# A chunked RWKV-7 recurrence with the tokens of both heads of a pair on one partition half

**Profiler page.** The page is one execution under the profiler, slowest core; times in us unless marked ns, Lnnn a source line. Parts: engine busy times, 40 slices in busy tenths (PEclk is TensorE's granted clock), DMA queues, the critical chain, the costliest instruction groups (busy, mean ns, idle before and its releaser), DMA issues.

```text
span 2132.3 us, 37963 instructions
## 1 busy us (share of the span) xinstructions
PE 2030.2 (95%) x15476; PEld 1130.2 (53%) x15476; DVE 1169.5 (55%) x2398; ACT 637.8 (30%) x1500; POOL 207.8 (10%) x331
## 2 busy tenths in 40 slices
PE   8999999888888988999988999999999999999999
PEld 6445656778886874444444444444444444444443
DVE  4375654466654557866466544545463636363626
ACT  5004552333432226666644122111111110102020
POOL 3000000344431002121111000000000000000000
PEclk9999999999998988999999999999999999999999
DMA  7001113101024611000063500111111111111102
GB/s 221 0 0 30 30 31 103 53 4 24 4 63 121 189 34 38 6 11 6 4 209 127 182 35 6 40 40 40 40 40 40 40 40 40 40 40 46 42 32 84
DMA packets 96909, 115.80 MB, mean 54 GB/s; under 512 B 32252, under 2 KB 68029, under 8 KB 96671
## 3 DMA queue, kind: packets, MB, share of 16 engines
q1 hardware_dynamic: 90718, 101.82, 15.2%
q10 hardware_dynamic: 4480, 7.34, 1.2%
q0 software_dynamic: 1536, 4.20, 0.6%
HBM read 104.75 MB, written 12.64 MB: 55 GB/s over the span
## 4 chain that ended last, share of the span: by engine, by line
PE 87%; DVE 5%; ACT 4%; issue 3%; DMA 1%; ACTq 0%; POOL 0%; POOLq 0%; DVEq 0%
PE psum L1452 81%; PE psum L2095 2%; ACT arena L1322 1%; PE psum L1979 1%; PE psum L2152 1%; ACT arena L1308 1%; DVE arena L2767 1%; DVE arena L2793 1%; PE psum L1818 0%; PE psum L1537 0%; ACTq L1273 0%; PE psum L2279 0%; DVE psum L2764 0%; PE psum L2092 0%; PE psum L1858 0%
## 5 line engine op out<-in xcount | busy, mean ns | idle before, releaser
L1452 PE MATMUL psum<-arena 64*64 64x64 f32 (+13 forms) x12520 | 1805.7, 346 | 69.7 <-issue 27.5
L1452 PEld LDWEIGHTS psum<-arena 64*64 64x64 f32 (+5 forms) x12520 | 918.6, 151 | 841.3 <-issue 664.4
L2950 DVE TENSOR_TENSOR arena<-arena,psum 128x512 f32<-128x512 f32 x51 | 35.1, 688 | 318.6 <-PE psum L1452 318.6
L1425 ACT ACTIVATE arena<-psum 128x512 f32<-128x512 f32 x51 | 30.3, 594 | 437.4 <-PE psum L1452 344.7
L1414 ACT ACTIVATE arena<-arena 128x512 f32<-128x512 f32 x64 | 40.2, 628 | 274.2 <-DVE arena L2964 168.0
L1308 ACT ACTIVATE arena<-psum 128x512 f32<-128x512 f32 (+1 forms) x148 | 80.7, 596 | 69.7 <-PE psum L2095 61.1
L2767 DVE TENSOR_REDUCE arena<-psum 128x1 f32<-128x640 f32 (+7 forms) x128 | 84.6, 703 | 15.1 <-PE psum L1452 13.5
L1322 ACT ACTIVATE arena<-psum,arena 128x640 f32<-128x640 f32 (+7 forms) x128 | 88.9, 703 | 11.4 <-DVE arena L2767 11.2
L2612 DVE TENSOR_TENSOR arena<-arena,psum 128x256 f32<-128x256 f32 x130 | 49.6, 418 | 71.0 <-PE psum L1452 71.0
L2095 PEld LDWEIGHTS psum<-ident,arena 128*128 128x128 f32 x528 | 58.4, 144 | 46.1 <-issue 22.4
L2095 PE MATMUL psum<-ident,arena 128*128 128x128 f32 x528 | 74.8, 286 | 3.0 <-DVE arena L2793 1.9
(11 more groups left out here) (322 smaller groups left out, 1816.6 us busy)
## 6 DMA issues: line engine op xcount, KB each, us to landing
arena<-in_w_up_dram SPq DMA_DIRECT2D x7, 2048.0 KB, 8.3
arena<-in_w_down_dram SPq DMA_DIRECT2D x7, 2048.0 KB, 7.7
arena<-in_cache_slc_kv_dram SPq DMA_DIRECT2D x96, 128.0 KB, 2.4
arena<-in_cache_cmp_kv_dram SPq DMA_DIRECT2D x72, 128.0 KB, 3.4
arena<-in_x_prompt_dram SPq DMA_DIRECT2D x16, 512.0 KB, 13.1
arena<-in_cache_cmp_kv_dram ACTq DMA_DIRECT2D x56, 128.0 KB, 3.5
arena<-in_w_in_dram SPq DMA_DIRECT2D x13, 512.0 KB, 3.7
arena<-in_w_in_dram SPq DMA_DIRECT2D x2, 2048.0 KB, 19.1
```

The lines of the kernel that those rows point to most:

```text
L1452: return nc.tensor.matmul(out, lhsT, rhs, start=start, stop=stop)
```

**Starting point.**

| | before |
|---|---|
| median of 3 runs | 2127.61 us (2124.38 to 2128.75) |
| the profiled execution | 2133.89 us, span 2132.3 us |
| PE busy | 2030.2 us (95%) |
| weight loads busy | 1130.2 us (53%) |
| VectorE busy | 1169.5 us (55%) |
| ScalarE busy | 637.8 us (30%) |
| GpSimd busy | 207.8 us (10%) |
| chain that ended last | PE 87%, DVE 5%, ACT 4%, issue 3% |

**Computes.**

```python
def rwkv7_time_mix(zs, shift_prev, wkv0, v_first, lp):
    ...
    r_h, k_h, v_h, a_h, d_h = heads(r), heads(k), heads(v), heads(a), heads(decay)
    def step(S, inp):
        r_t, d_t, kk_t, a_t, k_t, v_t = inp
        sa = jnp.einsum('bhvk,bhk->bhv', S, -kk_t)
        S = S * d_t[:, :, None, :] + sa[..., None] * (kk_t * a_t)[:, :, None, :] + v_t[..., None] * k_t[:, :, None, :]
        return S, jnp.einsum('bhvk,bhk->bhv', S, r_t)
    ...
    S_T, ys = lax.scan(step, wkv0.astype(f32), (tm(r_h), tm(d_h), tm(kk), tm(a_h), tm(k_h), tm(v_h)))
    y = jnp.moveaxis(ys, 0, 1)
    mean = jnp.mean(y, axis=-1, keepdims=True)
    var = jnp.mean(jnp.square(y - mean), axis=-1, keepdims=True)
    y = (y - mean) * lax.rsqrt(var + GN_EPS) * lp['lnx_w'].reshape(N_HEADS_RWKV, HEAD_DIM) + lp['lnx_b'].reshape(N_HEADS_RWKV, HEAD_DIM)
    y = y + jnp.sum(r_h * k_h * lp['r_k'], axis=-1, keepdims=True) * v_h
    y = y.reshape(B, T, D_RWKV) * g
    return y, S_T, zs[:, -1], v_first
```

**Change tried.** Tokens of both heads of a pair now lie on one partition half, that of the pair's parity. Keys, values and gates are turned, and the state is read, with 128 rows and 128 columns for both heads; the state is kept as a block-diagonal 128x128 block for each pair, with zeros between heads. The lora rows that are not the gate's are set to zero. The score products of both kinds are made together and masked in two operations; the first blocks of the inversion go to the columns of the same two banks (0 and 7), behind the masked scores. The state products write both banks, and the addition and the decay of the state's diagonal blocks take four and two operations of VectorE. Outputs are turned with two transposes for four, and ScalarE copies values and gates at once. The removed functions of TensorE stand in full above, so for these the diff shows only the new lines and the ones kept; in x_product and tu_product only the indices change.

```diff
-        xsb = work(HP, CH)
-        amt = work(2, HP, CH)
-        wsb, nu, yc, bv = (work(HP, CH) for _ in range(4))
-        sqy = wsb
+        xsb = work(2, 2, CH)
+        amt = work(2, 2, 2, CH)
+        wsb, nu = (work(2, 2, CH) for _ in range(2))
+        yc, bv = (work(HP, CH) for _ in range(2))
+        sqy = wsb.rearrange("p j h c -> p (j h) c")
         ystat = work(2, HP)
-        st = work(HP, HD)
-        atrb_r = ring(HP, 2, CH)
-        gtrk_r = ring(HP, 2, CH)
-        vtok_r = ring(HP, CH)
-        gtok_r = ring(HP, CH)
-        tokbk_r = ring(2, HP, CH)
-        tu_r = ring(2, 2, 2, CH)
+        st = work(HP, P)
+        ag_r = ring(2, 2, 2, P)
+        vg_r = ring(2, HP, CH)
+        tokbk_r = ring(2, 2, P)
+        tu_r = [work(2, 2, 2, CH) for _ in range(2)]
...
+        HBANK = (0, 7)
...
             def rows_act(c):
-                act.wait_ge(sem("rw_vt"), 2 * c + 2)
+                act.wait_ge(sem("rw_vt"), c + 1)
                 if c >= 3:
                     act.wait_ge(sem("rw_yo"), c - 2)
-                nc.scalar.activation(vtok_r[c % 3], shaped(banks[7][:, 0:256], HP, CH), ACT.Copy)
-                nc.scalar.activation(gtok_r[c % 3], shaped(banks[7][:, 256:512], HP, CH), ACT.Copy).then_inc(sem("rw_vgsb"), 1)
+                nc.scalar.activation(vg_r[c % 3].rearrange("p a b c -> p (a b c)"), banks[6], ACT.Copy).then_inc(sem("rw_vgsb"), 1)
...
+            def rows_turned(c):
+                if c == 0:
+                    pe.wait_ge(*once("rw_st0"))
+                for hp in range(HP):
+                    j, t = divmod(hp, 2)
+                    mm(banks[6][HALVES[t], j * P:(j + 1) * P], ft[:, F_V + hp, cols(c)], ident)
+                for t in range(2):
+                    ins = mm(shaped(banks[6][HALVES[t], 256:512], 2, P), ft[:, F_L, cols(c)], shaped(lora, 2, 2, P)[:, :, t, :])
                 ins.then_inc(sem("rw_vt"), 1)
+            def scores(c):
+                if c == 0:
                     pe.wait_ge(*once("bonus_out"))
+                    pe.wait_ge(sem("f_mx"), UNITS)
+                for hp in range(HP):
+                    j, t = divmod(hp, 2)
+                    for w, slot in enumerate((F_BK0, F_K)):
+                        for h in range(2):
+                            ins = mm(shaped(banks[HBANK[h]][HALVES[t], (2 * w + j) * P:(2 * w + j + 1) * P], 2, CH),
+                                     ft[HALVES[h], slot + hp, cols(c)], prs(HALVES[h], hp, CH * c, CH))
+                ins.then_inc(sem("rw_prod"), 1)
+            def first_blocks(c):
+                pe.wait_ge(sem("rw_prod_sb"), 2 * c + 2)
+                for hp in range(HP):
+                    j, t = divmod(hp, 2)
+                    here, other = CROSSED[t]
+                    for h in range(2):
+                        pr, bk0 = ft[HALVES[h], F_PR0 + hp, cols(c)], ft[HALVES[h], F_BK0 + hp, cols(c)]
+                        mm(banks[HBANK[h]][here, 384 + j * CH:384 + (j + 1) * CH], pr, bk0)
+                        ins = mm(banks[HBANK[h]][other, 256 + j * CH:256 + (j + 1) * CH], bk0, pr)
+                ins.then_inc(sem("rw_ab"), 1)
+            def keys_turned(c):
+                for hp in range(HP):
+                    j, t = divmod(hp, 2)
                     for q, slot in enumerate((F_BK0, F_K)):
+                        ins = mm(banks[5][HALVES[t], (2 * q + j) * P:(2 * q + j + 1) * P], ft[:, slot + hp, cols(c)], ident)
+                ins.then_inc(sem("rw_tok"), 1)
...
+            def w_product(c):
                 if c == NCH:
                     pe.wait_ge(*once("rw_pssb"))
+                if c > 0:
                     pe.wait_ge(sem("rw_st_yc"), 2 * c)
+                pe.wait_ge(sem("rw_toksb"), min(c + 2, NCH + 1))
+                ag, vg = ag_r[c % 3], vg_r[c % 3]
+                for j in range(2):
+                    for t, (here, other) in enumerate(CROSSED):
+                        out = banks[5][other, j * P:(j + 1) * P]
+                        if c < NCH:
+                            mm(out, ft[:, F_PR0 + 2 * j + t, cols(c)], st[:, 2 * j + t, :], True, False)
+                        else:
+                            mm(out, pst[:, 2 * j + t, 0, :], ident, True, False)
+                    for h in range(2):
+                        for here, other in CROSSED:
+                            ins = mm(banks[5][other, j * P + h * CH:j * P + (h + 1) * CH], ag[here, h, 1, j, 0:CH],
+                                     vg[here, 0, 2 * j + h, :], False, h == 1)
+                ins.then_inc(sem("rw_w_u"), 1)
+            def u_product(c):
+                tu = tu_r[c % 2]
                 pe.wait_ge(sem("rw_wsb"), c + 1)
                 pe.wait_ge(sem("rw_t"), 2 * (lev0(c) + nlev(c)))
+                for h in range(2):
+                    for j in range(2):
+                        for here, other in CROSSED:
+                            ins = mm(banks[5][here, j * P + h * CH:j * P + (h + 1) * CH], tu[other, h, 0, j, :], wsb[other, j, h, :])
+                ins.then_inc(sem("rw_w_u"), 1)
...
+            def state_product(c):
+                tokbk, vg = tokbk_r[c % 3], vg_r[c % 3]
+                pe.wait_ge(sem("rw_nu"), c + 1)
+                if c + 2 <= NCH:
+                    pe.wait_ge(sem("rw_ab_sb"), 2 * (c + 2) + 2)
+                for j in range(2):
+                    for q, rows_ in enumerate((nu.rearrange("p j h c -> p j (h c)"), shaped(vg[:, 0].rearrange("p a b -> p (a b)"), 2, P))):
+                        for t, here in enumerate(HALVES):
+                            mm(banks[HBANK[t]][:, j * P:(j + 1) * P], tokbk[here, q, j, :], rows_[here, j, :], q == 0, q == 1)
...
+            def y_product(c, j):
+                ag, vg = ag_r[c % 3], vg_r[c % 3]
+                if j == 0:
+                    if c >= 1:
+                        pe.wait_ge(sem("rw_mixed"), c)
+                    if 0 <= c - 7 < DEC_B:
+                        pe.wait_ge(sem("s0_ready"), c - 6)
+                    if c + 2 <= NCH:
+                        pe.wait_ge(sem("rw_vgsb"), c + 3)
+                for t, here in enumerate(HALVES):
+                    out = banks[6][here, j * P:(j + 1) * P]
                     if c < NCH:
+                        mm(out, ft[:, F_R + 2 * j + t, cols(c)], st[:, 2 * j + t, :], True, False)
                     else:
+                        mm(out, pst[:, 2 * j + t, 1, :], ident, True, False)
+                for h in range(2):
+                    for here in HALVES:
+                        mm(banks[6][here, j * P + h * CH:j * P + (h + 1) * CH], ag[here, h, 0, j, CH:], nu[here, j, h, :], False, False)
+                    for here in HALVES:
+                        ins = mm(banks[6][here, j * P + h * CH:j * P + (h + 1) * CH], ag[here, h, 1, j, CH:],
+                                 vg[here, 0, 2 * j + h, :], False, h == 1)
+                if j == 1:
                     ins.then_inc(sem("rw_y"), 1)
             def outputs_turned(c):
                 pe.wait_ge(sem("rw_yo"), c + 1)
                 if c + 3 <= NCH:
                     pe.wait_ge(sem("rw_vgsb"), c + 4)
+                for j in range(2):
+                    ins = nc.tensor.transpose(banks[6][:, j * P:(j + 1) * P], yc[:, 2 * j:2 * j + 2, :].rearrange("p a b -> p (a b)"), ident)
                 ins.then_inc(sem("rw_yt"), 1)
...
@@ -1865,41 +1843,23 @@
                     x_product(n - 1, 0, 0)
                     x_product(n - 1, 0, 1)
                 if outer:
-                    w_ready(n - 2)
-                for hp in range(HP):
-                    if outer:
-                        w_product(n - 2, hp)
-                    if new:
-                        value_turned(n, hp)
+                    w_product(n - 2)
                 if chain:
                     tu_product(n - 1, 0, 0)
                     tu_product(n - 1, 0, 1)
-                if 0 <= n - 9 < DEC_B:
-                    sample_state_turned(n - 9)
                 if new:
-                    ar_ready(n)
-                    ar_product(n, 0)
-                    ar_product(n, 1)
+                    rows_turned(n)
                 if chain:
                     x_product(n - 1, 1, 0)
                     x_product(n - 1, 1, 1)
                 if new:
-                    ar_product(n, 2)
-                    ar_product(n, 3)
-                    gate_rows(n)
+                    scores(n)
                 if chain:
                     tu_product(n - 1, 1, 0)
                     tu_product(n - 1, 1, 1)
                 if outer:
-                    u_ready(n - 2)
-                for hp in range(HP):
-                    if new:
-                        b_product(n, hp)
-                        a_product(n, hp)
-                for hp in range(HP):
-                    if outer:
-                        u_product(n - 2, hp)
+                    u_product(n - 2)
                 if n - 2 == NCH:
                     sample_values()
@@ -1908,6 +1868,10 @@
```

(115 more changed lines are left out.)

169 lines of the change are left out of this document (45 added, 124 removed).

**Predicted.** TensorE was taken to bound the recurrence, busy 13.32 of 14.30 us a period. Its own work summed to 0; 1.5 us of stalls over 16 periods gave +24 us: 2150 us, range 2110 to 2172 us, slower 0.62.

**After the run.** The kernel now needs 1.4% more time.

| | before | after |
|---|---|---|
| median | 2128.18 us (2124.38 to 2129.27, 4 runs) | 2157.14 us (2156.37 to 2158.31, 4 runs) |
| ratio | | 1.0141 (95%: 1.0128 to 1.0153) |
| span of the profiled execution | 2132.3 us | 2156.7 us |
| PE busy, matmul instructions | 2030.2 us, 15476 | 2051.3 us, 14370 |
| VectorE busy | 1169.5 us | 1183.6 us |

The changed kernel is 1.41% slower by the ratio, 29 us between the medians, although TensorE has 1106 matmul instructions fewer. The profiled execution of before (2133.89 us) lies above its median, so that the two traces differ by 24.4 us only.

What follows compares the result with a forecast made beforehand.

Steps and rivals of the forecast that it cites:

- 1.5 us more a period, all of it waits: Recurrence: 1 us of stalls for the state plus 0.5 us for the blocks, over 16 periods: +24 us.
- The state wait: Recurrence: the next w product waits for VectorE's longer state update; 1 us of stalls a period.
- the 2.0 us predicted: VectorE's state update: four additions near 0.28 us and two multiplications near 0.45 us, so +1.1 us.
- The wait for the first blocks of the inversion: First blocks wait for both masked scores, the third level's subtraction for the blocks; 0.5 us of stalls a period.
- Wide products take as many columns, TensorE's own work comes out even: TensorE a period: +0.4 us for values and gates, -0.2 us for two transposes, -0.2 us of issue, together 0.
- The prediction's other rate: TensorE instruction starts where two quadrants have work: 51 take 1.63 us, 32 ns each.
- The values' lost interleaving: Values interleaved with w products on all quadrants would run alone; with gates through a zero half, +0.4 us a period.
- Fewer instructions: TensorE's issue idle time in the recurrence shrinks as a period falls from 238 to 208 matmuls; -0.2 us.
- The way in which the kernel could have ended faster: TensorE's instructions are the limit and stalls hide in them: -1.7 us a period, 2100 us; faster had chance 0.29.
- Its start, 14.3 us a period: Spacing of the recurrence's chunks before the change: (614.6 - 386.3) / 16 = 14.3 us.

**Why the prediction of a slower kernel was right, and which terms were wrong.**

The kernel became 1.41% slower, 2157.14 us for 2128.18 us; 2150 us were predicted, 2110 to 2172 us. The main cause is that TensorE needs more time for the wide products: in 14 steady periods of the recurrence its busy time went from 184.1 to 203.6 us, 1.4 us a period, with 474 instructions a period before and 417 after. Fewer instructions did take away its issue gaps, but the new order put waits for VectorE in their place, so that its idle time fell only from 25.6 to 22.2 us. Experiments took away both parts. With three orders of work changed and every product kept, the waits went (idle 1.1 us), the busy time stayed at 203.7 us, and the kernel took 1.0068 instead of 1.0141 of the time before. With the state products made as 64x64 blocks of one head, the busy time fell to 195.1 us and the kernel took 1.0096. Both together left 1.0028.

The forecast came out near by luck. It had 1.5 us more a period, all of it waits, and nothing for TensorE's own work; measured are 1.16 us (225.84 - 209.62 over 14 periods), which are 1.4 us of TensorE's work less 0.24 us of idle time, and 4.8 us more in the first two periods.

1. **The state wait was predicted at 1 us a period: right in kind, too high as a wait.** The six operations on the state took 1.01 + 0.85 us, near the 2.0 us predicted, where two took 0.42 + 0.52 us. The wait itself was 0.6 us, behind the mean of the outputs that follows the state. When the product that waits for both (the first one that reads the new state) waited for the state alone, about 12 us went (ratio 1.0086).

2. **The wait for the first blocks of the inversion was predicted at 0.5 us: too low.** The trace has 0.84 us behind the subtraction and 0.3 us behind the score masks in a period that it shows, 14.9 us in 14 periods, 1.1 us each. Moving blocks and their masking behind the third level of the inversion, and the first half of the outputs ahead of the state products, gained about 13 us (ratio 1.0078). The prediction summed 1.5 us of waits; the trace has 23.1 us in 14 periods, 1.65 us each. This sum was right because the two errors cancelled. Within the steady periods the gains add: 9.7 and 12.6 us alone, 21.1 us together.

3. **"Wide products take as many columns, TensorE's own work comes out even" was wrong.** The sum was +0.4 us for the products, -0.2 us for two transposes and -0.2 us for issue. Measured, the busy time rose from 13.1 to 14.5 us a period, and it was the same with the waits taken away, so it is no part of them. The part that a run isolates is the state product, 0.61 us a period (8.6 us of busy time in 14 periods, 9.6 us of the whole): by the code its columns are as many as before (8 products of 128, before 16 of 64), but each product occupies two of the array's four 64x64 quadrants instead of one, and half of what it makes is never read. The blocks that replaced it are no undoing of the change, as they are spread over all four quadrants, which the state products before were not. The Trainium skill, page "TensorE: Matmul & The Clock Gate", section "Part 3: Packing small matmuls", says that small matmuls on different tiles of the array run at the same time. By that the trace agrees: 44 instructions on all four quadrants started in 0.65 us, 15 ns apart, at over 200 ns each. The prediction's other rate, 32 ns where two quadrants have work, mixes widths: 16 of those 51 instructions have 128 columns and not 64.

4. **The values' lost interleaving, part of an estimated 0.4 us, is about 0.2 us.** Taken apart in the kernel before, it raised TensorE's busy time from 184.1 to 187.2 us in 14 periods, and the ratio was 0.9985 (0.9972 to 0.9997). There the issue gaps took it up; the changed kernel has none.

5. **Fewer instructions were priced at 0.2 us a period: too low.** The gaps went from 24.0 us to none in 225 us, 1.6 us a period. That is the gain the change had to give, and it was hidden by 1.65 us of waits. The way in which the kernel could have ended faster (2100 us, limited by instructions) failed at TensorE's own time: without any wait it still took 14.70 us a period, far above the 12.6 us that this way needed. Its start, 14.3 us a period, was too low as well, as it averages in the first two periods of 7.8 and 10.9 us; the steady ones took 15.0 us.

Open: of the 1.4 us of TensorE's work, the state products explain 0.6 us and the values perhaps 0.2 us. The reads of the state and the turned keys and values remain wide, and matmuls of three weight shapes (64x64, 64x128, 128x64) now follow each other where nearly all were 64x64; no run separates these. Splitting the reads was not tried, since the two row halves would write the same partitions of one PSUM bank at the same time. The Trainium skill, page "TensorEngine Tiling (Array Packing)", section "Restrictions and Gotchas", says that different row tiles cannot access one bank at once. The kernel before does write one bank from both row halves, on different partition halves, in its w products, whose instructions started tens of ns apart at over 200 ns each; there the measurement decides. The same partitions at once no run shows. Open is also where the loss lies that stays in the whole kernel when the waits are gone (0.68%) or both edits are in (0.28%, 6 us): the traced steady periods are then shorter than those of the kernel before (14.6 and 14.2 us for 15.0 us), the first two are 3.3 and 4.6 us longer, and the granted clock of the runs was lower (median 0.981 for 0.986). What makes the issue gaps is open as well.

**What to carry to other kernels.**

Where small matmuls already fill the array side by side, fewer and wider ones can save instructions and still cost time: here 12% fewer instructions took 11% more busy time. Price them in columns times occupied quadrants, as the state products suggest, and ask what they make that nothing reads. When operands are moved together into shared banks, look at what each producer must now wait for, and keep one piece of independent work behind each vector operation that TensorE waits for. Compare an engine's busy time over the same piece of work, from one instruction of a period to the same one some periods later: here it stayed within 1% when only waits changed, and so told work from waiting. A gain in one stage of a trace is not yet that gain in the whole kernel: 21 us went in the recurrence and 15.5 us in the ratio.

**What the runs showed of the hardware.**

TensorE had gaps without any visible wait mainly where instructions were dense: 24.0 us of 225 with 7151 matmul instructions (32 a us), 18.9 us with 7265 in the kernel with the turned values apart, 3.1 us with 6806 in the kernel with both edits, 1.1 us with 6420 in the reordered one and none with 5830 in the changed kernel. This goes with the count of instructions, but no run separates it from their kind.

The busy time of TensorE in 14 periods of the same products was 202.8 to 204.5 us in four kernels whose idle time there went from 1.1 to 22.2 us.

The granted clock of whole executions went with their time: of thirteen runs of the kernel before on one chip, the shortest took 2119.08 us at a mean of 0.989 and the longest 2128.66 us at 0.984. In the steady periods the clock was 1.00 in every trace.

VectorE's time for a state operation hardly falls with its partitions: 64x256 elements took 420 ns (the chunk's two decays) where 128x256 took 523 ns on average and 425 ns at the median, so that splitting by halves doubled it.
